# Two-layer decoder trunk on eight cores: the last head of the first mixer gets an instruction order of its own, with the output projection of tiles 0 and 1 between its steps

## The diff under test

The loop of periods ends after 15 (h = 0 to 14) on each engine, and then `pe_last`, `pool_last`, `act_last` and `dve_last` run the remaining steps of units 56 to 63 in an order of their own. `pe_last` has the matmuls of output tiles 0 and 1 between them, in groups of five; the last of each sum, e = 15, comes when the outputs of head 15 are there. For this the output weights are cut into eight pieces of four heads by 512 columns (instead of two heads by 1024), in other slots and issued at other places; the two column halves of a tile go to PSUM banks 0 and 2 or 1 and 3; the tiles of x and the temporary tC have other slots. The output loop then starts at tile 2. Bank assignments and waits of the second layer follow the moved buffers. Shown without the lines that only replace a bank's index.

```diff
--- before
+++ after
@@ -40,7 +40,7 @@
     hgqv_d = din("hg_w_qv", [16, 128, 2048])
-    hgwo_d = din("hg_w_out", [4, 128, 4096])
+    hgwo_d = din("hg_w_out", [8, 128, 2048])
     lbl_d = din("lbl", [128, 16, 2])
...
@@ -126,10 +126,10 @@
-        wo0 = [bf16v(k, 2048).rearrange("p (c n) -> p c n", n=1024) for k in (16, 0, 4, 8, 28, 20, 24, 12)]
+        wo0 = [bf16v(k, 2048).rearrange("p (c n) -> p c n", n=512) for k in (16, 0, 4, 8, 36, 20, 12, 48)]
         wo1 = [bf16v(k, 4096).rearrange("p (c n) -> p c n", n=1024) for k in (53, 61, 69, 37)]
-        xin = [[f32v(k, 1024) for k in (44, 48, 77, 89)], [f32v(k, 1024) for k in (81, 0, 4, 8)]]
-        tC = [f32v(40, 1024), f32v(32, 1024)]
+        xin = [[f32v(k, 1024) for k in (44, 28, 77, 89)], [f32v(k, 1024) for k in (81, 0, 4, 8)]]
+        tC = [f32v(24, 1024), f32v(32, 1024)]
         lnp_g = [f32v(81, 1024), f32v(12, 1024)]
...
@@ -302,13 +302,6 @@
                 pool_wo0(1)
-            if h == 15:
-                pool.wait_ge(f_ps, 64)
-                pool.wait_ge(z_ps, 64)
-                pool_wo0(2)
-                pool.wait_ge(q_ps, 60)
-                pool.wait_ge(v_ps, 60)
-                pool_wo0(3)
             pool_kt(base + 2)
...
@@ -317,25 +310,55 @@
             pool_kh(base + 3)
-            if h == 15:
-                pool.wait_ge(qt_ok, 62)
-                pool_wo0(4)
-                pool.wait_ge(g_ok, 64)
-                pool_wo0(5)
-                pool_wo0(6)
             pool_oT(base - 2)
             pool_gd(base + 4)
             pool_oT(base - 1)
             pool_kt(base + 4)
             pool_kh(base + 4)
             pool_gd(base + 5)
-            if h == 15:
-                pool.wait_ge(q_ps, 64)
-                pool.wait_ge(v_ps, 64)
-                pool_wo0(7)
             pool_M(base + 3)
-            pool_M(base + 4)
-            pool_kt(base + 5)
+            if h < 14:
+                pool_M(base + 4)
+                pool_kt(base + 5)
+        def pool_last():
+            pool_gd(62)
+            pool_kt(61)
+            pool_kh(61)
+            pool.wait_ge(f_ps, 64)
+            pool.wait_ge(z_ps, 64)
+            pool_wo0(2)
+            pool_gd(63)
+            pool_kt(62)
+            pool.wait_ge(q_ps, 60)
+            pool.wait_ge(v_ps, 60)
+            pool_wo0(3)
+            pool.wait_ge(o_ps, 60)
+            pool_wo0(4)
+            pool_kt(63)
+            pool_kh(62)
+            pool_M(60)
+            pool.wait_ge(kt_ok, 62)
+            pool_wo0(5)
+            pool.wait_ge(v_ps, 64)
+            pool.wait_ge(q_ps, 64)
+            pool_wo0(6)
+            pool.wait_ge(kt_ok, 64)
+            pool.wait_ge(sz_ok, 64)
+            pool_wo0(7)
+            pool_oT(56)
+            pool_M(61)
+            pool_kh(63)
+            pool_oT(57)
+            pool_M(62)
+            pool_oT(58)
+            pool_oT(59)
+            pool_M(63)
+            pool_oT(60)
+            pool_oT(61)
+            pool_oT(62)
+            pool_oT(63)
...
@@ -417,8 +440,9 @@
             pool_M(0)
-            for h in range(17):
+            for h in range(15):
                 pool_period(h)
+            pool_last()
...
@@ -442,7 +466,8 @@
             sp.dma_start(out=xin[0][0], in_=x_d[0:128, :]).then_inc(ld_x[0], 16)
-            sp.wait_ge(sz_ok, 64)
+            sp.wait_ge(kh_ok, 62)
+            sp.wait_ge(qt_ok, 62)
             sp.dma_start(out=xin[0][1], in_=x_d[128:256, :]).then_inc(ld_x[1], 16)
...
@@ -485,6 +510,16 @@
         F_BANK, Z_BANK, Q_BANK, V_BANK = (3, 2, 3, 1), (0, 2, 0, 2), (2, 3, 0, 3), (1, 1, 1, 0)
+        K_BANK = (0, 2, 1, 3)
+        def q_bank(U):
+            return 2 if U == 62 else Q_BANK[U % 4]
+        def v_bank(U):
+            return 1 if U == 63 else V_BANK[U % 4]
+        def out_bank(L, tt, nb):
+            return nb * 2 + tt % 2 if L == 0 else (tt % 2) * 2 + nb
...
@@ -632,15 +666,9 @@
             pe_F(base + 5, qt_ok, base + 1)
-            if last:
-                pe_Q(base + 1, qt_ok, base)
-            else:
-                pe_Q(base + 1, th_ok, base + 5)
+            pe_Q(base + 1, th_ok, base + 5)
             pe_T(base + 1)
-            if last:
-                pe_Q(base + 2, v_ok, base)
-            else:
-                pe_Q(base + 2, sz_ok, base + 5)
+            pe_Q(base + 2, sz_ok, base + 5)
             if 2 <= h <= 9:
...
@@ -677,6 +699,72 @@
             pe_F(base + 8, qt_ok, base + 4)
+        def pe_part(tt, nb, e0, e1):
+            for e in range(e0, e1):
+                if e == 0 and tt == 0 and nb == 0:
+                    pe.wait_ge(v_ok, 60)
+                if e == 0 and tt == 1 and nb == 0:
+                    pe.wait_ge(v_ok, 64)
+                if e == 0 and tt == 0 and nb == 1:
+                    pe.wait_ge(qt_ok, 63)
+                if e == 0 and tt == 1 and nb == 1:
+                    pe.wait_ge(qt_ok, 64)
+                if e == 14 and tt == 0:
+                    pe.wait_ge(oT_ok, 57)
+                if e == 15:
+                    pe.wait_ge(oT_ok, 61)
+                if e % 4 == 0:
+                    pe.wait_ge(ld_wo0[nb * 4 + e // 4], 16)
+                mm = pe.matmul(banks[out_bank(0, tt, nb)], oT[:, e, tt * 128:(tt + 1) * 128], wo0[nb * 4 + e // 4][:, e % 4, :],
+                               start=(e == 0), stop=(e == 15))
+            return mm
+        def pe_last():
+            pe_part(0, 0, 0, 5)
+            pe_T(60)
+            pe_V(61, v_ok, 61)
+            pe_Sc(60)
+            pe_NM(58)
+            pe_UU(60)
+            pe_O(59)
+            pe_Q(61, qt_ok, 60)
+            pe_V(62, v_ok, 62)
+            pe_T(61)
+            pe_Q(62, qt_ok, 61)
+            pe_V(63, v_ok, 63)
+            pe_Sc(61)
+            pe_NM(59)
+            pe_UU(61)
+            pe_Q(63, qt_ok, 62)
+            pe_O(60)
+            pe_part(0, 0, 5, 10)
+            pe_NM(60)
+            pe_T(62)
+            pe_Sc(62)
+            pe_part(0, 0, 10, 15)
+            pe_O(61)
+            pe_UU(62)
+            pe_part(1, 0, 0, 5)
+            pe_NM(61)
+            pe_part(1, 0, 5, 10)
+            pe_T(63)
+            pe_Sc(63)
+            pe_part(1, 0, 10, 15)
+            pe_UU(63)
+            pe_O(62)
+            pe_part(0, 1, 0, 5)
+            pe_NM(62)
+            pe_part(0, 1, 5, 10)
+            pe_O(63)
+            pe_part(0, 1, 10, 15)
+            pe_NM(63)
+            pe_part(0, 0, 15, 16).then_inc(c_ps, 1)
+            pe_part(0, 1, 15, 16).then_inc(c_ps, 1)
+            pe_part(1, 0, 15, 16).then_inc(c_ps, 1)
+            pe_part(1, 1, 0, 16).then_inc(c_ps, 1)
...
@@ -717,12 +805,10 @@
                         pe.wait_ge(oT1_ok, 48 + tt + 1)
-                    if L == 0 and tt == 0 and nb == 0 and e % 2 == 0:
-                        pe.wait_ge(ld_wo0[e // 2], 16)
                     if L == 1 and tt == 0 and nb == 0 and e % 4 == 0:
                         pe.wait_ge(ld_wo1[e // 4], 16)
-                    w = wo0[e // 2][:, e % 2, :] if L == 0 else wo1[e // 4][:, e % 4, :]
-                    mm = pe.matmul(banks[(tt % 2) * 2 + nb], oT[:, e, tt * 128:(tt + 1) * 128], w[:, nb * 512:(nb + 1) * 512],
+                    w = wo0[nb * 4 + e // 4][:, e % 4, :] if L == 0 else wo1[e // 4][:, e % 4, nb * 512:(nb + 1) * 512]
+                    mm = pe.matmul(banks[out_bank(L, tt, nb)], oT[:, e, tt * 128:(tt + 1) * 128], w,
                                    start=(e == 0), stop=(e == 15))
...
@@ -1015,9 +1102,37 @@
             act_tF(base + 8)
-            act_sq(base + 3)
+            if h < 14:
+                act_sq(base + 3)
             act_E1(base + 5)
             act_tZ(base + 8)
+        def act_last():
+            act_aa(61)
+            act_sq(59)
+            act_LnN(58)
+            act_ExpN(58)
+            act_E2(62)
+            act_E1(62)
+            act_E2(63)
+            act_E1(63)
+            act_LnN(59)
+            act_ExpN(59)
+            act_sq(60)
+            act_aa(62)
+            act_LnN(60)
+            act_ExpN(60)
+            act_sq(61)
+            act_aa(63)
+            act_LnN(61)
+            act_ExpN(61)
+            act_sq(62)
+            act_LnN(62)
+            act_ExpN(62)
+            act_sq(63)
+            act_LnN(63)
+            act_ExpN(63)
...
@@ -1281,22 +1397,51 @@
             dve_qt(base + 4)
-            dve_kT(base + 4)
+            if h < 14:
+                dve_kT(base + 4)
             dve_V(base + 4)
             dve_mask(base + 3)
+        def dve_last():
+            dve_scan(62)
+            dve_kT(60)
+            dve_mask(60)
+            dve_V(61)
+            dve_N(60)
+            dve_scan(63)
+            dve_V(62)
+            dve_u(59)
+            dve_qt(61)
+            dve_kT(61)
+            dve_V(63)
+            dve_mask(61)
+            dve_N(61)
+            dve_qt(62)
+            dve_u(60)
+            dve_kT(62)
+            dve_mask(62)
+            dve_N(62)
+            dve_qt(63)
+            dve_u(61)
```

(50 more changed lines are left out.)

## The computation

```python
def chunked_gated_recurrence(q, k, v, log_f):   # per head; S is the state
    # S_t = diag(f_t) S_{t-1} + k_t v_t^T ; o_t = S_t^T q_t
    ...
def hgrn2_mixer(h, w_in, w_out, lower_bound, norm_w):
    q, fx, i, z = jnp.split(jnp.einsum('btd,de->bte', h, w_in), 4, axis=-1)
    f = lb + (1.0 - lb) * jax.nn.sigmoid(fx)
    o = chunked_gated_recurrence(q, (1.0 - lb) * jax.nn.sigmoid(-fx), i, jnp.log(f))
    o = rms_norm(o) * norm_w
    return jnp.einsum('btd,de->bte', o * jax.nn.silu(z), w_out)

def reference(...):
    for layer in range(DEPTH):
        h = x * (1.0 + scale) + shift
        y = hgrn2_mixer(h, ...) if layer % 2 == 0 else swa_mixer(h, ...)
        x = layer_norm(DEEPNORM_ALPHA * x + (1.0 + gate) * y, ln_g[layer], ln_b[layer])
    return x
```

## Baseline

| | us |
|---|---|
| median of 3 runs | 1263.35 (1261.93 to 1263.96) |
| the profiled execution's own time | 1264.44 |
| its span on the slowest core (core 0) | 1263.4 |
| spans of cores 0 to 7 | 1263.4, 1250.1, 1262.8, 1250.8, 1257.0, 1252.5, 1260.3, 1249.6 |

### Profiler output for the unedited kernel

One profiled execution on the slowest core, in us unless ns is written; L12 is line 12 of the kernel. 1 busy time (PEld: TensorE's weight loads), 2 busy tenths in 40 slices (PEclk: granted clock), 3 DMA queues, 4 the chain that ended last, 5 costly groups with the idle time before them and its releaser, 6 DMA issues.

```text
span 1263.4 us, 28704 instructions; the slowest of 8 cores (1249.6 to 1263.4 us)
## 1 busy us (share of the span) xinstructions
PE 1155.9 (91%) x9064; PEld 645.9 (51%) x9064; DVE 835.1 (66%) x1488; ACT 734.4 (58%) x1235; POOL 667.6 (53%) x524
## 2 busy tenths in 40 slices
PE   0489999999999999999679999999999999979995
PEld 0246665666665666666435545544444444434442
DVE  0247777777777877777627666267666767675775
ACT  1477767777777677777424565366666666641222
POOL 2036767778767677777827676021222222224877
PEclk9999999999999999999779999999999999999998
DMA  9933444444320121232264653031311104020553
GB/s 166 271 80 52 67 68 68 69 68 68 50 54 4 33 35 35 35 51 35 48 153 123 183 146 117 1 68 35 67 35 35 35 2 84 2 85 34 152 164 117
DMA packets 21602, 94.63 MB, mean 75 GB/s; under 512 B 3280, under 2 KB 3536, under 8 KB 17744
## 3 DMA queue, kind: packets, MB, share of 16 engines
q0 software_dynamic: 10368, 55.71, 24.5%
q1 hardware_dynamic: 11088, 37.09, 8.9%
HBM read 123.33 MB, written 16.78 MB: 111 GB/s over the span
## 4 chain that ended last, share of the span: by engine, by line
PE 62%; POOL 11%; DMA 9%; issue 7%; DVE 6%; ACT 5%; DVEq 0%; POOLq 0%; ACTq 0%; SPq 0%
PE pair L725 11%; PE bank L752 9%; PE bank L793 8%; PE pair L532 8%; POOL sb_arena L212 5%; PE pair L521 4%; DMA sb_oT<-xT 3%; PE pair L543 3%; PE pair L558 3%; PE pair L810 3%; DMA sb_arena<-x 3%; PE pair L823 2%; POOL sb_arena L222 2%; DMA sb_oT<-ada_w 2%; DVE sb_arena L1175 1%
## 5 line engine op out<-in xcount | busy, mean ns | idle before, releaser
L725 PE MATMUL pair<-sb_arena,sb_oT 128*128 128x512 bf16 x1024 | 230.6, 387 | 3.7 <-DMA sb_arena<-hg_w_out 3.5
L362 POOL TENSOR_TENSOR sb_arena<-sb_arena,sb_den 128x512 f32<-128x512 f32 x64 | 66.7, 1042 | 279.7 <-DVE sb_den L1346 279.7
L725 PEld LDWEIGHTS pair<-sb_arena,sb_oT 128*128 128x128 bf16 x1024 | 101.7, 100 | 126.5 <-issue 13.5
L1324 DVE TENSOR_TENSOR sb_arena<-sb_arena 128x1024 bf16<-128x1024 bf16 x124 | 92.6, 747 | 70.2 <-ACT sb_arena L1074 69.9
L1074 ACT ACTIVATE sb_arena<-pair 128x1024 bf16<-128x1024 f32 x124 | 126.6, 1021 | 20.6 <-PE pair L810 17.4
L347 POOL TENSOR_TENSOR sb_arena<-sb_arena 128x1024 f32<-128x1024 f32 x32 | 84.9, 2654 | 85.3 <-ACT sb_arena L1041 85.2
L521 PE MATMUL pair<-sb_hT,sb_arena 128*128 128x512 bf16 x512 | 122.6, 383 | 6.0 <-ACT sb_hT L894 5.6
L558 PE MATMUL pair<-sb_arena,sb_hT 128*128 128x128 bf16 x2048 | 125.1, 221 | 2.7 <-DMA sb_arena<-hg_w_qv 2.7
L543 PE MATMUL pair<-sb_hT,sb_arena 128*128 128x512 bf16 x512 | 124.2, 387 | 3.1 <-DVE sb_arena L1166 3.1
L532 PE MATMUL pair<-sb_hT,sb_arena 128*128 128x512 bf16 x512 | 122.0, 381 | 2.1 <-ACT sb_arena L904 2.1
L204 POOL TENSOR_TENSOR sb_arena<-sb_arena 128x512 f32<-128x512 f32 x64 | 67.3, 1052 | 106.0 <-DVE sb_arena L1175 101.3
(11 more groups left out here) (115 smaller groups left out, 2063.0 us busy)
## 6 DMA issues: line engine op xcount, KB each, us to landing
out<-sb_arena SPq DMA_DIRECT2D x32, 512.0 KB, 3.5
sb_oT<-ada_w POOLq DMA_DIRECT2D x12, 1024.0 KB, 14.7
sb_arena<-sw_w_in POOLq DMA_DIRECT2D x9, 1024.0 KB, 9.1
sb_arena<-hg_w_fz POOLq DMA_DIRECT2D x16, 512.0 KB, 9.8
sb_arena<-hg_w_qv POOLq DMA_DIRECT2D x16, 512.0 KB, 7.1
sb_arena<-x SPq DMA_DIRECT2D x16, 512.0 KB, 7.2
sb_arena<-out SPq DMA_DIRECT2D x16, 512.0 KB, 4.9
sb_oT<-xT POOLq DMA_DIRECT2D x3, 2048.0 KB, 42.1
```

Source lines behind the costliest of these rows:

```text
L725: mm = pe.matmul(banks[(tt % 2) * 2 + nb], oT[:, e, tt * 128:(tt + 1) * 128], w[:, nb * 512:(nb + 1) * 512], start=(e == 0), stop=(e == 15))
L1324: dve.tensor_tensor(p_, p_, Mk[o % 2][:, 1 - b, :, :].rearrange("p h t -> p (h t)"), ALU.mult).then_inc(pm1_ok, 1)
```

## Forecast, written ahead of the run

TensorE sets the pace but is starved; with its gaps filled, GpSimd binds (about 28 us). Tiles 0 and 1 complete near 640 instead of 663 us, 23 us, less about 2 given back: 1263.4 - 21 = 1242 us, range 1235 to 1251.

## Measured

Run time went down by 1.0%.

The changed kernel takes 1250.22 us (median of 4 runs, 1248.54 to 1251.25), beside 1263.65 us for the kernel before on the same chip: a ratio of 0.9895, 95% interval 0.9878 to 0.9912, so 13.4 us less. The prediction was 1242 us with a range to 1251: the direction held, and the size was 64% of the 21 us forecast. In the last two experiments cores 0 to 3 ran at a lower granted clock than cores 4 to 7 in all kernels, so only cores 4 to 7 are compared there; two executions in which the compared cores ran slow as well are left out of the means.

A forecast was written before the change was run, and what follows sets the result against it.

The forecast's parts named there:

- the 21 us forecast: Whole kernel: 23 us from tiles 0 and 1, about 2 us given back, so 1263.4 - 21 = 1242 us.
- The gain possible in the stretch: Core 0, last four units: 18.1 us idle plus at most 13.5 us clock deficit, at most 31 us to win.
- GpSimd as the limit: Last units after the change: GpSimd binds with about 28 us of operations and DMA issues, from 606 to 634 us.
- the landing of the weights: Weight pieces, 9.8 us each to landing, share queues with x and may hold the second half-width another 2 us.
- the start of the normalisation: Tile 0's first transpose follows its matmuls more closely and gives back about 2 us while normalisation chain and parameters arrive.
- The parameters named beside it: At tile 0's first transpose: the normalisation's parameters, still arriving with its chain, share in the about 2 us given back.
- What carries to the end: From tile 3 on TensorE is full, so the 21 us gain reaches the end.
- The strongest way to the other side: Last units: fixed order and late weights and ln rows leave TensorE waiting as before, about 1267 us; slower 0.03.

The follow-up runs named there:

- the last two experiments: Changed kernel with tile 0's transpose behind output tile 3, alone, then with weight pieces 2 and 3 issued in period 14: mean spans 1247.9 and 1242.3 us (cores 4 to 7).

## Review

### Why the prediction came out right in direction and too large in size

**The main cause of the 13.4 us.** Before the change TensorE waited for the dependency steps of the last four units, with a granted clock of 0.80 from 602 to 640 us and 0.67 from 640 to 650 us. The change gives these units an order of their own and puts 45 of the 64 matmuls of output tiles 0 and 1 between them. On core 0 the clock is then 1.00 up to 640 us, TensorE is idle for 9.7 instead of 18.1 us between 602 and 650 us, and the two tiles are complete at 646.9 instead of 663.3 us. Two halves of about equal size make the gain: with the new order but the 45 matmuls behind the last unit's output step, the mean span of the eight cores fell from 1255.3 to 1250.1 us; with them in the gaps it fell to 1244.8 us. The first half holds the order of the steps and the new cut of the weights together; no run took them apart.

**The gain possible in the stretch: sized rightly.** The forecast took 18 us of idle time and at most 13.5 us of clock as what there was to win, and expected the two tiles to end 23 us earlier. When two weight pieces were also issued 17 and 20 us earlier, the two tiles ended 28.0 us earlier (635.3 us), 25.6 of them after allowing for the 2.4 us by which that core entered the stretch earlier. GpSimd as the limit, with 28 us of work from 606 to 634 us, was right for the last units: in that run its last gated output was done at 634.3 us, 28.8 us after the first step of its part. The last unit's output step on TensorE comes 27.2 us behind a fixed step of GpSimd with the 45 matmuls before it and 27.4 us with them behind it, so they do fit into the gaps. With the weights there in time, they are worth 10 us of the end of tiles 0 and 1 on core 0 (33.1 instead of 43.1 us behind that step).

**The step that failed: the landing of the weights.** It was put at 2 us, "may hold the second half-width for another 2 us". It was 6.5 us of waiting on core 0 (3.2 to 6.5 on the eight cores), and 1.7 us more because the 22 matmuls and the norm sum behind the second wait took 6.65 us instead of 4.97 (22 at 0.216, and 0.22): 8.2 us in all beside the 2 of the forecast. The estimate took 9.8 us from issue to landing for one piece. But six pieces, tiles of x and two rows of parameters share one stream: the DMA share was 1.02 from 620 to 632 and 1.00 from 632 to 640 us, so what counts is the sum of the work and when it starts. It started at 612.5 us, because GpSimd issues the third piece only behind three steps of the last head, though its slot was free when the last z and f projections had ended, some 18 us before. Issuing two pieces there, in microseconds in which the queues were idle, gave 1245.76 us instead of 1250.22 and took 4.0 us off the mean span (on another chip, where the kernel before was 0.5 us faster in this mean). This belongs to the new order: the same two pieces early in the kernel before gave 1.0001 times its time, because its last four pieces were still issued at 626 and 634 us.

The Trainium skill says in "DMA: Bandwidth & Descriptors", section "Issuing engines are not separate DMA queues", that transfers started by the scalar, sync or gpsimd engine all run on the same 16 DMA engines and interleave. By that rule, the trace agrees: the tiles of x from SyncE's queue and the weights from GpSimd's share one full stretch of 1.00.

**The other step that was too small: the start of the normalisation.** It was put at 2 us. The first transpose of tile 0 waits 2.2 us on core 0 (1.4 to 3.1 by core), and tile 3 behind it takes 8.76 instead of 7.07 us: 3.9 us in all. The reason given, that the transpose now follows its matmuls more closely, was right. From tile 0's last matmul to its transpose pass 13.2 us on core 0 (13.2 or 13.6 on the others where all records are there), the time of the normalisation on VectorE, ScalarE and GpSimd. Before, 64 matmuls lay in between (13.8 us at 0.216), and TensorE didn't wait there. In the new order tiles 0 and 1 are completed together, and only 49 do (10.6 us); where they run at the full clock, 3.1 us of waiting remain. The parameters named beside it had no part on this core: they landed at 647.2 us, and GpSimd began at 650.3, when ScalarE released it. So the early weight pieces did not shorten this wait (3.1 us on core 0); they gained by completing tile 0 sooner. With the transpose one tile later, a wait of 3.3 us came at tile 2's transpose, with the same 8.76 us behind it, and cores 4 to 7 were 2.3 to 2.7 us slower in the mean.

The transfers bind here only when TensorE ends still earlier. When tiles 0 and 1 were made independent of the late weights (multiplied by pieces already there), they ended at 635.6 us but the time stayed at 1249.65 us: GpSimd waited 6.5 us for the parameters on core 0, the first transpose waited 3.1 to 6.0 us and later ones waited again.

The slower matmuls behind each wait are the clock: the granted clock of 640 to 645 us is 0.66 and that of 655 to 660 us 0.73, after waits of 3.5 and 2.2 us. The price is not the same after each wait: from the first transpose to the end of tile 3 most cores of the changed kernel took 9.6 to 9.7 us instead of 8.0, but three cores in the runs of the variants took 8.0 us behind waits of 2.0 to 3.1 us. "TensorE: Matmul & The Clock Gate" of the Trainium skill, section "Wait — 56ns, not 53.3ns?", gives 426.7 ns from start to start for 512 columns at 1.2 GHz and 215.7 ns at 2.4 GHz. By that, the trace agrees: 32 such matmuls at the full clock took 7.07 us, of which 31 starts at 215.7 ns are 6.69 and the last one's 0.38 the rest.

**What carries to the end.** The forecast let the 21 us of core 0 reach the time undiminished. Core 0's span fell by 16.1 us (1263.4 to 1247.3), the time by 13.4 us. On core 0 tile 3 ended only 12.4 us earlier (665.8 instead of 678.2 us). Of the rest, 2.3 us come from three later transposes, for which TensorE waited before (0.3 to 0.8 us each) and no longer does on this core. Another 1.6 us are luck: behind a wait of 2.3 us at the start of the second layer's scores, which both kernels have, eight matmuls took 3.29 us before and 1.90 after; such a slow stretch came there on three of eight cores before and on two of eight after. Before, four even cores had waited 1.8 to 3.5 us for the last weights while the odd ones had not (the last piece landed 14.1 to 16.0 us after its issue on the even cores, 10.8 to 11.8 us on the odd ones; what makes this difference was not tested); in the new order all eight wait. So the spread between the cores shrank, the odd cores gained least (3.4 to 9.1 us), and the slowest core is another one. The time lies inside the forecast's range by only 0.8 us (its upper end was 1251).

**The strongest way to the other side**, a fixed order that holds one engine behind another so that TensorE waits as long as before, did not come: waits for compute engines in the stretch fell from 14.5 to 3.2 us on core 0, the transpose aside.

**What stays open.** What makes one core enter the stretch 2 to 4 us sooner than another, or than in another run, was not tested. Nor is it known how much of the gain the run independent of the late weights gave back: the mean span was 1241.3 us in the one execution that was profiled and up to 1246.0 in the others. An order that completes tile 0 well before tile 1, so that more matmuls stand before its transpose, was not tried.

### What to carry to other kernels

When idle slots on the limiting engine are to be filled, add up the transfers that the filling work needs, with their total time at a full queue and the moment when the first may start; the landing time of a single transfer says little. Look for the point where a transfer's slot is free but its issuing engine stands behind other work, and check that the last transfers are issued earlier too; here the earlier issue gave nothing where they weren't. When tiles are finished closer together than before, count the matmuls that are left between a tile's last one and the step that needs its result. With a time set by the slowest of eight cores, compare all cores before forecasting: the core that gains most may be only the one that was slowest before.

### What the runs showed that was not expected

The weight pieces, loaded as float32 and stored as bfloat16, took twice the queue time of plain transfers for the same bytes written. From 600 to 665 us of the changed kernel on core 0:

```profile
q0 software_dynamic: 864, 3.15, 31.5%
q1 hardware_dynamic: 1214, 4.45, 22.0%
```

The columns are packets, MB written, and share of 16 engines. The six weight pieces take 31.5% of 65 us for 3.15 MB, so 3.4 us for each 0.52 MB written (twice that is read); the plain transfers take 22.0% for 4.45 MB, so 1.7 us for 0.52 MB. Counted by bytes read, the two are alike. Whether it is the bytes read that count, or the other queue (q0) that the casting transfers use, no run here separates. The weights are therefore 59% of the DMA work of this stretch though they are 41% of the bytes written.

The other surprise is that a wait of 2 to 3.5 us can cost half to three quarters of itself again at the lower clock behind it (1.7 us after 3.5 and after 2.2 us on core 0), and can also cost nothing: the wait of 2.3 us at the start of the second layer's scores was followed by 1.4 us of loss on core 0 before (eight matmuls in 3.29 instead of 1.90 us) and by none after.
